# Prompt attention of a two-layer decoder trunk: the order in which query tiles are taken

## The chip, the cores and the metric

The kernel runs on one core of a Trainium2 chip. The metric is the time of one execution in device microseconds (us). The names of the engines in the profile: PE is TensorE (matrix multiplies and transposes), PEld its weight loads, DVE is VectorE, ACT is ScalarE, POOL is GpSimd, SP is SyncE.

## The reference

One inference step of a two-layer decoder for a prompt of 1024 tokens and 8 sample tokens. Layer 0 is a matrix-memory mixer with a pooling mixer, layer 1 is multi-head latent attention; each is followed by a squared-ReLU MLP. The part that matters here is the attention of the prompt in layer 1: 8 heads, causal, over 1024 positions. Cut to that:

```python
def mla_attend(q_lat, q_pe, keys_c, keys_pe, q_pos, k_pos):
    s = (einsum('bthr,bsr->bhts', q_lat, keys_c) + einsum('bthd,bsd->bhts', q_pe, keys_pe)) * MLA_SCALE
    s = jnp.where(k_pos[None, :] <= q_pos[:, None], s, -jnp.inf)
    pr = jax.nn.softmax(s, axis=-1)
    return einsum('bhts,bsr->bthr', pr, keys_c)
```

## The kernel before

The program goes through its stages one after the other: input projection, matrix memory, output projection, MLP, then layer 1 with its projections, the prompt attention, the attention of the sample tokens, output projection, and a second MLP. Every engine has its own list of instructions, written by hand and executed in that order; semaphores join the lists. There is no scheduler that could change an order.

The prompt attention takes the 8 heads in 4 pairs (`pair(i)`, one function on each of TensorE, VectorE and ScalarE; pair 0 is written out, pairs 1 to 3 are a loop). Each pair first makes its queries, keys and values, then attends. A head has 8 query tiles of 128 tokens; tile t sees t+1 key blocks of 128, so tile 0 is the smallest (128 columns) and tile 7 the largest (1024). A pair has 16 tiles, numbered m = 0 to 15. The work of tile m:

- `scores(m)`, TensorE, L2118 to L2122: five matmuls for each 512 key columns, into one of two score areas of PSUM (even m, odd m).
- `maxima(m)`, VectorE: the causal mask is added on the diagonal block (L1604), then the row maximum (L1606).
- `exps(m)`, ScalarE, L1088: the exponential with its row sum.
- `normalise(m)`, VectorE: reciprocal (L1613) and multiplication of the row (L1615).
- `transposes(m)`, TensorE, L2131: t+1 blocks of 128x128, in groups of up to 4 blocks, a group in one of two PSUM banks.
- `copies(m)`, ScalarE, L1096: each group is copied to SBUF.
- `values(c)`, TensorE, L2141 and L2143: for tiles 2c and 2c+1 together, probabilities times values; its length follows the larger of the two tiles.
- `output(c)`, VectorE, L1621: the result is copied out of PSUM.

TensorE's list is `scores(0)`, and then for every m: `scores(m+1)`, `transposes(m)`, and from m = 2 on at every even m also `values(m/2-1)`; `values(7)` ends the pair. VectorE's list is `maxima(m)`, `normalise(m)`, and at every odd m from 3 on `output((m-3)/2)`. ScalarE's is `exps(m+1)` between `copies(m-1)` and `copies(m)`. So while VectorE and ScalarE take tile m through mask, maximum, exponential and normalisation, TensorE may do no more than what its list has before `transposes(m)`, which is the scores of tile m+1; then it has to wait for `normalise(m)`.

Before the change tile m of a pair is tile t = m mod 8 of head m div 8: both heads go 0 to 7.

Of the kernel before, what the change touches and what calls it, by code (L numbers as in the profile page):

```python
# [16 lines left out]
P = 128  # L17
# [34 lines left out]
NPT = SEQ // P  # L52
# [46 lines left out]
PJ, PJ_S, PJ_L = 28, 25, 16  # L99

GROUPS = [[(f, min(4, t + 1 - f)) for f in range(0, t + 1, 4)] for t in range(NPT)]
GBASE = [sum(len(GROUPS[j % NPT]) for j in range(m)) for m in range(2 * NPT + 1)]
GPAIR = GBASE[-1]


# [23 lines left out]
def build(nc, a, o):  # L129
    with ExitStack() as ctx:  # L130
# [142 lines left out]
        PT = [tz(NPT, 2, P) for _ in range(2)]  # L273
# [563 lines left out]
        def _(act):  # L837
# [210 lines left out]
            def pair(i):  # L1048
                j = 0

                def evacuate(unit, dst, src, scale=1.0):
                    nonlocal j
                    act.wait_ge(sem("pj_mm"), i * PJ + (unit + 1))
                    act.activation(dst, src, ACT.Copy, scale=scale).then_inc(sem("pj_s"), 1)
                    j += 1
                for b in range(NB):
                    evacuate(b, qpe[:, blk(b)], bank[b % 4][:, 0:TB], SCALE)
                for h in range(2):
                    for b in range(NB):
                        v = 3 + 3 * h + b  # L1060
                        if b == NB - 1:
                            act.wait_ge(sem("pj_mm"), i * PJ + (v + 1))
                            act.activation(qsm[:, h, :], bank[v % 4][:, TB - NS:TB], ACT.Copy, scale=SCALE)
                        evacuate(v, qh[h][:, blk(b)], bank[v % 4][:, 0:TB], SCALE)
                for h in range(2):
                    for b in range(NB):
                        v = 9 + 3 * h + b
                        evacuate(v, kh[h][:, blk(b)], bank[v % 4][:, 0:TB])
                evacuate(15, ukT, bank[15 % 4].rearrange("p (r h n) -> p r h n", r=2, h=2))
                for t in range(NPT):  # L1070
                    v = 19 + t
                    evacuate(v, Vp[:, t, :], bank[v % 4][:, 0:2 * P])
                evacuate(27, qlat[:, :, ds(i * 2, 2), :], bank[27 % 4][:, 0:32].rearrange("p (r h b) -> p r h b", r=2, h=2))
                assert j == PJ_S
                if isinstance(i, int):
                    for n in range(NPT + 1):
                        rows = P if n < NPT else NS
                        act.wait_ge(sem("lat_t"), n + 1)
                        wait(act, f"lat_out{n % 2}", 32 * (n // 2))
                        act.copy(ltok[n % 2][0:rows, :], bank[6 + n % 2][0:rows, 0:KVR + ROPE]).then_inc(sem("lat_tok"), 1)  # L1080

                def exps(m):
                    n = i * 16 + m
                    L = (m % NPT + 1) * P
                    act.wait_ge(sem("att_mx"), n + 1)
                    wait(act, "att_tg", i * GPAIR + (GBASE[m - 1] if m else GBASE[15] - GPAIR))
                    wait(act, "att_rd", n - 1)
                    act.activation(pr[m % 2][:, 0:L], psum[:, m % 2 * 1024:m % 2 * 1024 + L], ACT.Exp, bias=nmx[:, m % 2:m % 2 + 1],  # L1088
                                   accum_out=den[:, m % 2:m % 2 + 1]).then_inc(sem("att_e"), 1)

                def copies(m):
                    for g, (first, count) in enumerate(GROUPS[m % NPT]):
                        gi = GBASE[m] + g
                        act.wait_ge(sem("att_tg"), i * GPAIR + (gi + 1))
                        wait(act, "att_pv", i * NPT + (m // 2 - 1))
                        act.copy(PT[m // 2 % 2][:, first:first + count, m % 2, :], bank[4 + gi % 2][:, 0:count * P].rearrange("p (k t) -> p k t", t=P))\  # L1096
                           .then_inc(sem("att_pt"), 1)

                exps(0)
                for m in range(16):  # L1100
                    if m + 1 < 16:
                        if m > 0:
                            copies(m - 1)
                        exps(m + 1)
                    else:
                        copies(m - 1)
                copies(15)
# [72 lines left out]
        def _(dve):  # L1180
# [381 lines left out]
            def pair(i):  # L1562
# [34 lines left out]

                def maxima(m):
                    n = i * 16 + m
                    t = m % NPT  # L1600
                    at = m % 2 * 1024
                    dve.wait_ge(sem("att_s"), n + 1)
                    diag = psum[:, at + t * P:at + (t + 1) * P]
                    dve.tensor_tensor(diag, diag, causal, ALU.add).then_inc(sem("att_mask"), 1)  # L1604
                    dve.wait_ge(sem("att_mask"), n + 1)
                    dve.tensor_reduce(nmx[:, m % 2:m % 2 + 1], psum[:, at:at + (t + 1) * P], AX.X, ALU.max, negate=True)\  # L1606
                       .then_inc(sem("att_mx"), 1)

                def normalise(m):
                    n = i * 16 + m  # L1610
                    L = (m % NPT + 1) * P
                    dve.wait_ge(sem("att_e"), n + 1)
                    dve.reciprocal(rden[:, m % 2:m % 2 + 1], den[:, m % 2:m % 2 + 1]).then_inc(sem("att_rd"), 1)  # L1613
                    dve.wait_ge(sem("att_rd"), n + 1)
                    dve.tensor_scalar(pr[m % 2][:, 0:L], pr[m % 2][:, 0:L], rden[:, m % 2:m % 2 + 1], None, ALU.mult)\  # L1615
                       .then_inc(sem("att_p"), 1)

                def output(c):
                    dve.wait_ge(sem("att_pv"), i * NPT + (c + 1))
                    t = 2 * c % NPT  # L1620
                    dve.tensor_copy(oT[:, ds(i * 2 + 2 * c // NPT, 1), t * P:(t + 2) * P], bank[6 + c % 2][:, 0:2 * P].unsqueeze(1))\  # L1621
                       .then_inc(sem("att_o"), 1)

# [141 lines left out]
        def _(pe):  # L1765
# [289 lines left out]
            def pair(i):  # L2055
# [52 lines left out]
                pe.wait_ge(sem("pj_l"), i * PJ_L + PJ_L)  # L2108

                def scores(m):  # L2110
                    h, t = divmod(m, NPT)
                    wait(pe, "att_e", i * 16 + (m - 1))
                    at, L = m % 2 * 1024, (t + 1) * P
                    r = slice(ROPE * h, ROPE * (h + 1))
                    for c in range(0, L, 512):
                        e = min(L, c + 512)
                        out, q = psum[:, at + c:at + e], slice(t * P, (t + 1) * P)
                        pe.matmul(out, qh[h][:, q], kh[h][:, c:e], start=True, stop=False)  # L2118
                        pe.matmul(out, qh[h][:, q], khl[h][:, c:e], start=False, stop=False)
                        pe.matmul(out, qhl[h][:, q], kh[h][:, c:e], start=False, stop=False)  # L2120
                        pe.matmul(out, qrope[h][:, q], krope[:, c:e], start=False, stop=False)
                        mm = pe.matmul(out, qrope[h][r, q], krope_low[r, c:e], start=False, stop=True)  # L2122
                    mm.then_inc(sem("att_s"), 1)

                def transposes(m):
                    pe.wait_ge(sem("att_p"), i * 16 + (m + 1))
                    for g, (first, count) in enumerate(GROUPS[m % NPT]):
                        gi = GBASE[m] + g
                        wait(pe, "att_pt", i * GPAIR + (gi - 1))
                        for k in range(count):  # L2130
                            mm = pe.transpose(bank[4 + gi % 2][:, k * P:(k + 1) * P],  # L2131
                                              pr[m % 2][:, (first + k) * P:(first + k + 1) * P], ident)
                        mm.then_inc(sem("att_tg"), 1)

                def values(c):
                    t = 2 * c % NPT
                    wait(pe, "att_o", i * NPT + (c - 1))
                    pe.wait_ge(sem("att_pt"), i * GPAIR + GBASE[2 * c + 2])
                    v = Vp[:, :, 2 * c // NPT * P:(2 * c // NPT + 1) * P]
                    for k in range(t + 1):  # L2140
                        pe.matmul(bank[6 + c % 2][:, 0:2 * P], v[:, k, :], PT[c % 2][:, k, :, :].rearrange("p a t -> p (a t)"),  # L2141
                                  start=(k == 0), stop=False)
                    pe.matmul(bank[6 + c % 2][:, P:2 * P], v[:, t + 1, :], PT[c % 2][:, t + 1, 1, :], start=False, stop=True)\  # L2143
                        .then_inc(sem("att_pv"), 1)
# [179 lines left out]
```

## Time and profile before

| | us |
|---|---|
| median of three runs (lowest, highest) | 2781.76 (2780.49, 2782.83) |
| the profiled execution | 2774.59 |
| its span, from the first instruction to the last | 2772.8 |
| TensorE busy in the span | 2647.7 (95%) |
| prompt attention, all four pairs with their projections (1377.2 to 1737.0 in the span, the first projection excepted) | 359.8 |

The profiled execution is 7.2 us shorter than the median. Differences are worked out inside the profiled execution and then added to the median. Times in rows are counted from the start of the span. A window row gives a stretch's length and in it each engine's busy time; its figure PEclk is TensorE's clock as granted, 1.00 for 2.4 GHz and 0.50 for 1.2 GHz. A timeline row stands for one instruction or a few alike (x count); the time in square brackets is how long its engine stood idle before it, and for whom.

### The profile page before, as it was taken

Reading aid. Unit: us, or ns where it says so; the run is one execution under the profiler, and the core shown is the slowest. Engines: PE = TensorE matmul, PEld = TensorE weight load, DVE = VectorE, ACT = ScalarE, POOL = GpSimd, SP = SyncE. Lnnn points to the kernel's source line nnn. Section 1 sums busy time; section 2 is a strip of 40 time slices with the busy share of each in tenths; the row PEclk is TensorE's granted clock in tenths of the full one; section 3 lists DMA queues with packets and bytes.
Section 4 is the critical chain, followed back from the end, with each engine's and each line's share of the span. In section 5 each row is a group of like instructions: output and inputs, shape, how many; then the busy total and the mean of one; then the engine's idle time right before and its main releaser. Section 6 shows DMA issues by size and latency. Waiting matters only on the chain.

```text
span 2772.8 us, 42435 instructions
## 1 busy us (share of the span) xinstructions
PE 2647.7 (95%) x16925; PEld 2441.8 (88%) x16925; DVE 1131.3 (41%) x2070; ACT 605.1 (22%) x1308; POOL 814.6 (29%) x433
## 2 busy tenths in 40 slices
PE   8999479999999999999999999898989999999998
PEld 8999466899999999999667667677989999999998
DVE  4446543422222222254545435456662232223224
ACT  3003541200110011131233333352220011101113
POOL 1007401333333333323000000334553333333330
PEclk9999799999999999999999999999999999999999
DMA  3124301211111111111100000884221111111101
GB/s 95 47 72 130 99 16 38 69 46 46 46 49 49 45 45 45 38 53 27 38 1 20 19 0 32 284 278 118 59 62 46 53 46 45 45 45 45 45 30 61
DMA packets 191166, 168.60 MB, mean 61 GB/s; under 512 B 16037, under 2 KB 180135, under 8 KB 186830
## 3 DMA queue, kind: packets, MB, share of 16 engines
q1 hardware_dynamic: 172926, 115.33, 14.1%
q0 software_dynamic: 7584, 41.98, 4.3%
q10 hardware_dynamic: 10551, 9.83, 1.1%
q8 instruction: 73, 1.20, 0.2%
q14 instruction: 32, 0.25, 0.0%
HBM read 157.97 MB, written 9.36 MB: 60 GB/s over the span
## 4 chain that ended last, share of the span: by engine, by line
PE 73%; issue 16%; DVE 5%; ACT 1%; SPq 1%; POOL 1%; DMA 1%; PEld 1%; POOLq 0%; DVEq 0%; PEldq 0%; ACTq 0%
PE psum L1976 26%; PE psum L1992 25%; PE psum L1815 7%; PE psum L506 4%; PE psum L2178 2%; PE psum L2016 2%; PE psum L2268 2%; SPq L533 1%; PE psum L2190 1%; PE psum L2213 1%; DVE Zr L429 1%; PEld psum L1771 1%; DVE M L437 1%; DVE M L1722 1%; POOL M L730 0%
## 5 line engine op out<-in xcount | busy, mean ns | idle before, releaser
L1493 DVE TENSOR_TENSOR X<-psum,X 128x344 f32<-128x344 f32 x384 | 197.7, 516 | 472.6 <-PE psum L1992 472.6
L1976 PE MATMUL psum<-Gr,Mr 128*128 128x344 f32 x1536 | 368.3, 321 | 8.7 <-DVE Zr L429 8.7
L1992 PE MATMUL psum<-Zr 128*128 128x344 f32 x2304 | 365.9, 320 | 1.2 <-DVE X L1493 1.2
L1992 PE MATMUL psum<-Zr,Mr 128*128 128x344 f32 x2304 | 365.7, 320 | 0.0
L1976 PE MATMUL psum<-Gr,Zr 128*128 128x344 f32 x1536 | 365.4, 320 | 0.0
L1992 PEld LDWEIGHTS psum<-Zr 128*128 128x128 f32 x2304 | 363.4, 188 | 1.5 <-DVE X L1493 1.5
L1992 PEld LDWEIGHTS psum<-Zr,Mr 128*128 128x128 f32 x2304 | 363.5, 188 | 0.0
L1021 ACT ACTIVATE Zr<-M 128x344 fp32r<-128x344 f32 x192 | 94.5, 492 | 1180.1 <-DVE M L1481 1180.1
L765 POOL TENSOR_TENSOR Mr<-W,ones 128x1024 fp32r<-128x1024 f32 x72 | 141.1, 1960 | 585.5 <-PE psum L1976 216.5
L765 POOL TENSOR_TENSOR Zr<-W,ones 128x1024 fp32r<-128x1024 f32 x75 | 147.1, 1961 | 516.4 <-PE psum L1992 232.9
L1976 PEld LDWEIGHTS psum<-Gr,Mr 128*128 128x128 f32 x1536 | 267.2, 189 | 9.7 <-DVE Zr L429 9.4
L1976 PEld LDWEIGHTS psum<-Gr,Zr 128*128 128x128 f32 x1536 | 265.9, 188 | 0.0
L1976 PE MATMUL psum<-Zr,Mr 128*128 128x344 f32 x768 | 246.4, 321 | 0.0
L1976 PE MATMUL psum<-Zr 128*128 128x344 f32 x768 | 245.7, 320 | 0.0
L1815 PE MATMUL psum<-Gr,Wr 128*128 128x344 f32 (+1 forms) x1008 | 241.2, 321 | 1.5 <-DVE Wr L1212 1.3
L1481 DVE SCALAR_TENSOR_TENSOR M<-psum,rstd 128x344 f32<-128x344 f32 x192 | 99.1, 516 | 323.3 <-PE psum L1976 323.1
L506 PE MATMUL psum<-Z,W 128*128 128x344 f32 x768 | 223.3, 453 | 2.4 <-DVE Mr L1572 1.7
L506 PEld LDWEIGHTS psum<-Z,W 128*128 128x128 f32 x768 | 145.5, 190 | 78.6 <-DVE Mr L1572 2.2
L1484 DVE TENSOR_TENSOR Zr<-M,Zr 128x344 fp32r<-128x344 f32 x192 | 124.6, 649 | 181.8 <-ACT M L1022 181.8
L767 POOL TENSOR_TENSOR Zr<-W,Zr 128x1024 fp32r<-128x1024 f32 x75 | 187.1, 2494 | 5.9
L767 POOL TENSOR_TENSOR Mr<-W,Mr 128x1024 fp32r<-128x1024 f32 x72 | 181.6, 2523 | 5.6
L1815 PEld LDWEIGHTS psum<-Gr,Wr 128*128 128x128 f32 (+1 forms) x1008 | 170.4, 183 | 5.9 <-DVE Wr L1212 1.8
(363 smaller groups left out, 3579.5 us busy)
## 6 DMA issues: line engine op xcount, KB each, us to landing
W<-in_w_up SPq DMA_DIRECT2D x64, 512.0 KB, 4.0
W<-in_w_down SPq DMA_DIRECT2D x64, 512.0 KB, 3.5
W<-in_w_in SPq DMA_DIRECT2D x26, 512.0 KB, 4.0
W<-in_w_out SPq DMA_DIRECT2D x20, 512.0 KB, 3.7
Z<-in_x_prompt SPq DMA_DIRECT2D x8, 512.0 KB, 6.9
M<-kq_scratch ACTq DMA_DIRECT2D x8, 512.0 KB, 4.1
out_y_p<-Z SPq DMA_DIRECT2D x8, 512.0 KB
M<-decay_scratch SPq DMA_DIRECT2D x6, 512.0 KB, 3.6
```

What stands on the lines that cost most here:

```text
L506: mm = pe.matmul(out, w, rhs(k), start=(k == 0), stop=(k == len(weights) - 1))
L765: pool.tensor_tensor(wh, raw, ones[:, 0:1].to_broadcast([P, D]), ALU.mult).then_inc(sem("mlp_hi"), 1)
L767: pool.tensor_tensor(wl, raw, wh.bitcast(F32), ALU.subtract).then_inc(sem("mlp_split"), 1)
L1021: act.activation(hh[layer][:, m, blk(b)], rt[v % 2], ACT.Square).then_inc(sem("mlp_hh"), 1)
L1481: dve.scalar_tensor_tensor(out=rt[v % 2], in0=bank[v % DBANKS][:, 0:TB], scalar=0.0, in1=rstd[:, blk(b)], op0=ALU.max, op1=ALU.mult).then_ ...
L1484: dve.tensor_tensor(hl[layer][:, m, blk(b)], rs[v % 2], hh[layer][:, m, blk(b)].bitcast(F32), ALU.subtract)\
L1493: dve.tensor_tensor(x[:, m, blk(b)], bank[v % DBANKS][:, 0:TB], x[:, m, blk(b)], ALU.add)\
L1815: mm = pe.matmul(bank[v % DBANKS][0:rows, 0:TB], w[:, k, 0:rows], r[:, k, blk(b)], start=(k == 0 and c == 0), stop=(k == KD - 1 and c == 2))
L1976: mm = pe.matmul(bank[v % DBANKS][:, 0:TB], w[:, k, :], r[:, k, blk(b)], start=(k == 0 and c == 0), stop=(k == KD - 1 and c == 2))
L1992: mm = pe.matmul(bank[v % DBANKS][:, 0:TB], w[:, k, :], r[:, k, blk(b)], start=(k == 0 and c == 0), stop=(k == KH - 1 and c == 2))
L2016: mm = pe.matmul(bank[v % DBANKS][:, 0:TB], w_[:, k, :], r[:, k, blk(b)], start=(k == 0 and c == 0), stop=(k == KD - 1 and c == 2))
L2178: mm = pe.transpose(bank[t % 4][:, k * P:(k + 1) * P], src, ident)
```

## The change

A table TILE gives the tile of each of the 16 places of a pair: 7, 6, ... 0 for the first head, 0, 1, ... 7 for the second. Every place that said m mod 8 now asks the table, and so do the counts of groups (GBASE). As a pair of tiles of the first head now comes with the larger tile first, `copies` files a tile by its own number's parity, and `values` and `output` take the smaller of the two. Counts of instructions, shapes, buffers and semaphores stay; lines from L102 on move down by one, so that scores are L2119 to L2123 after the change, transposes L2132 and values L2142 and L2144.

```diff
 GROUPS = [[(f, min(4, t + 1 - f)) for f in range(0, t + 1, 4)] for t in range(NPT)]
-GBASE = [sum(len(GROUPS[j % NPT]) for j in range(m)) for m in range(2 * NPT + 1)]
+TILE = list(range(NPT - 1, -1, -1)) + list(range(NPT))
+GBASE = [sum(len(GROUPS[TILE[j]]) for j in range(m)) for m in range(2 * NPT + 1)]
...
                 def exps(m):
                     n = i * 16 + m
-                    L = (m % NPT + 1) * P
+                    L = (TILE[m] + 1) * P
...
                 def copies(m):
-                    for g, (first, count) in enumerate(GROUPS[m % NPT]):
+                    for g, (first, count) in enumerate(GROUPS[TILE[m]]):
...
-                        act.copy(PT[m // 2 % 2][:, first:first + count, m % 2, :], bank[4 + gi % 2][:, 0:count * P].rearrange("p (k t) -> p k t", t=P))\
+                        act.copy(PT[m // 2 % 2][:, first:first + count, TILE[m] % 2, :], bank[4 + gi % 2][:, 0:count * P].rearrange("p (k t) -> p k t", t=P))\
...
                 def maxima(m):
-                    t = m % NPT
+                    t = TILE[m]
...
                 def normalise(m):
-                    L = (m % NPT + 1) * P
+                    L = (TILE[m] + 1) * P
...
                 def output(c):
-                    t = 2 * c % NPT
+                    t = min(TILE[2 * c], TILE[2 * c + 1])
...
                 def scores(m):
-                    h, t = divmod(m, NPT)
+                    h, t = m // NPT, TILE[m]
...
                 def transposes(m):
-                    for g, (first, count) in enumerate(GROUPS[m % NPT]):
+                    for g, (first, count) in enumerate(GROUPS[TILE[m]]):
...
                 def values(c):
-                    t = 2 * c % NPT
+                    t = min(TILE[2 * c], TILE[2 * c + 1])
```

TensorE's list near the beginning of a pair, before: between the transposes of tile 0 (one block) and of tile 1 (two blocks) stand the scores of the tile after, with 384 columns (Zr, Mr and Wr are the queries and keys, cst the identity matrix).

```order
L2131 MATMUL psum<-cst,Z 128x128
L2118 MATMUL psum<-Zr 128x384
L2119 MATMUL psum<-Mr,Zr 128x384
L2120 MATMUL psum<-Zr,Mr 128x384
L2121 MATMUL psum<-Mr 128x384
L2122 MATMUL psum<-Zr,Mr 128x384
L2131 MATMUL psum<-cst,Z 128x128 x2
```

The same place after the change: the transposes of tile 7, the scores of tile 5 (512 and 256 columns) and the transposes of tile 6.

```order
L2132 MATMUL psum<-cst,Z 128x128 x8
L2119 MATMUL psum<-Zr 128x512
L2120 MATMUL psum<-Mr,Zr 128x512
L2121 MATMUL psum<-Zr,Mr 128x512
L2122 MATMUL psum<-Mr 128x512
L2123 MATMUL psum<-Zr,Mr 128x512
L2119 MATMUL psum<-Zr 128x256
L2120 MATMUL psum<-Mr,Zr 128x256
L2121 MATMUL psum<-Zr,Mr 128x256
L2122 MATMUL psum<-Mr 128x256
L2123 MATMUL psum<-Zr,Mr 128x256
L2132 MATMUL psum<-cst,Z 128x128 x7
```

So the scores that TensorE does while tile m passes through VectorE and ScalarE belong to a tile one larger in the rising order, and to one smaller in the falling order.

ScalarE's list at the change of heads, before: the exponential of head 0's largest tile, then that of head 1's smallest, and only then the copies of the large tile.

```order
L1088 ACTIVATE Z,M<-psum,M 128x1024
L1096 COPY Z<-psum 128x4x128
L1096 COPY Z<-psum 128x3x128
L1088 ACTIVATE Z,M<-psum,M 128x128
L1096 COPY Z<-psum 128x4x128 x2
L1088 ACTIVATE Z,M<-psum,M 128x256
```

The same place after the change: two smallest tiles follow each other, with tile 1 on either side.

```order
L1089 ACTIVATE Z,M<-psum,M 128x256
L1097 COPY Z<-psum 128x3x128
L1089 ACTIVATE Z,M<-psum,M 128x128
L1097 COPY Z<-psum 128x2x128
L1089 ACTIVATE Z,M<-psum,M 128x128
L1097 COPY Z<-psum 128x128
L1089 ACTIVATE Z,M<-psum,M 128x256
```

The large tiles of head 0, with the longest values of that head, have moved from the end of the head to the opening of the pair.

## Rows read from the trace of the kernel before

**Rows 1.** The page, engines: busy us, share of the span, instructions
```profile
PE 2647.7 (95%) x16925; PEld 2441.8 (88%) x16925; DVE 1131.3 (41%) x2070; ACT 605.1 (22%) x1308; POOL 814.6 (29%) x433
```

**Rows 2.** Windows, pairs 0 to 3: first scores to mask of place 10; last, rest
```profile
1377.21:1411.01 33.80, 33.46 (x153) 24.92 (x154) 17.55 (x44) 13.81 (x35) 0.00 (x0) 0.90 0.15 41
1475.86:1510.83 34.97, 33.57 (x153) 24.65 (x154) 17.37 (x44) 12.30 (x33) 0.00 (x0) 0.90 0.14 39
1575.86:1609.31 33.45, 32.20 (x153) 23.75 (x154) 17.45 (x44) 12.30 (x33) 0.00 (x0) 0.95 0.14 39
1674.27:1707.49 33.22, 32.08 (x153) 23.42 (x154) 17.46 (x45) 12.30 (x33) 0.00 (x0) 0.95 0.00 0
...
1707.49:1734.78 27.29, 24.55 (x120) 17.94 (x120) 12.98 (x28) 10.05 (x23) 4.00 (x4) 1.00 0.26 96
```

**Rows 3.** Timeline of TensorE, pair 3: start, us, line, tiles, shape, count, idle
```profile
1674.27 0.32 PE L2118 MATMUL psum<-Zr 128*128 128x128 f32 x1 [0.57 <-ACT M L1054]
...
1677.14 0.32 PE L2131 MATMUL psum<-cst,Z 128*128 128x128 f32 x1 [0.97 <-DVE Z L1615]
...
1682.06 0.60 PE L2141 MATMUL psum<-Z 128*128 128x256 f32 x2
...
1682.63 0.48 PE L2118 MATMUL psum<-Zr 128*128 128x512 f32 x1
...
1684.99 0.66 PE L2131 MATMUL psum<-cst,Z 128*128 128x128 f32 x4
...
1693.54 0.48 PE L2118 MATMUL psum<-Zr 128*128 128x512 f32 x1
...
1696.62 0.98 PE L2131 MATMUL psum<-cst,Z 128*128 128x128 f32 x7
1697.44 2.32 PE L2141 MATMUL psum<-Z 128*128 128x256 f32 x10
...
1699.74 0.30 PE L2118 MATMUL psum<-Zr 128*128 128x128 f32 x1
...
1700.62 1.09 PE L2131 MATMUL psum<-cst,Z 128*128 128x128 f32 x8
1701.46 0.37 PE L2118 MATMUL psum<-Zr 128*128 128x256 f32 x1
...
1702.50 0.33 PE L2131 MATMUL psum<-cst,Z 128*128 128x128 f32 x1
1702.86 3.29 PE L2141 MATMUL psum<-Z 128*128 128x256 f32 x14
...
1706.12 0.42 PE L2118 MATMUL psum<-Zr 128*128 128x384 f32 x1
...
1707.38 0.44 PE L2131 MATMUL psum<-cst,Z 128*128 128x128 f32 x2
```

**Rows 4.** Timeline of VectorE, pair 3, for tile 0, an output and tile 7
```profile
1700.74 0.29 DVE L1604 TENSOR_TENSOR psum<-psum,cst 128x128 f32<-128x128 f32 x1
...
1702.08 0.29 DVE L1615 TENSOR_SCALAR Z<-Z,M 128x128 f32<-128x128 f32 x1
...
1719.33 0.42 DVE L1621 COPY G<-psum 128x256 f32 x1
...
1724.97 0.30 DVE L1604 TENSOR_TENSOR psum<-psum,cst 128x128 f32<-128x128 f32 x1 [0.25 <-PE psum L2122]
...
1728.00 0.75 DVE L1615 TENSOR_SCALAR Z<-Z,M 128x1024 f32<-128x1024 f32 x1
```

**Rows 5.** Windows with the clock at half, one in each pair's opening
```profile
1377.21:1384.29 7.08, 7.01 (x21) 5.29 (x22) 3.15 (x10) 3.19 (x9) 0.00 (x0) 0.50 0.65 169
1479.86:1486.69 6.83, 6.59 (x18) 4.55 (x19) 3.84 (x11) 2.24 (x8) 0.00 (x0) 0.50 0.27 84
1578.85:1582.27 3.42, 3.42 (x10) 2.49 (x11) 1.79 (x5) 0.99 (x4) 0.00 (x0) 0.50 0.82 245
1677.84:1681.25 3.41, 3.41 (x10) 1.78 (x9) 1.96 (x6) 1.52 (x6) 0.00 (x0) 0.50 0.00 0
```

## The prediction

> **What bounds the kernel now.** I read the page first: TensorE is busy for 95% of the span [rows 1], so time is lost or won where TensorE has to wait or runs at half clock. Then I cut each pair's attention at the mask of place 10 (head 1, tile 2). From there on both orders have the same instructions with the same neighbours, 27.29 us in pair 3, and the next pair's projections begin behind the same last `values`; what the change is worth must appear before that cut. The first parts are 33.80, 34.97, 33.45 and 33.22 us [rows 2], 135.44 together, and in them TensorE is busy for all but 0.3 to 1.4 us. That hides two losses: a matmul row's busy time is longer at half clock, and each pair has a stretch at half clock in its opening, 7.08, 6.83, 3.42 and 3.41 us long [rows 5].
>
> Next the timelines of pair 3. VectorE and ScalarE form one chain per tile: mask, maximum, exponential, reciprocal, normalise. From mask to the end of normalise tile 0 takes 1702.08 + 0.29 − 1700.74 = 1.63 us and tile 7 takes 1728.00 + 0.75 − 1724.97 = 3.78 [rows 4], so 0.307 more for each tile: 1.94, 2.24, 2.55, 2.86, 3.17 and 3.47 for tiles 1 to 6. The chain of place m+1 starts when that of m has ended and when TensorE has finished scores(m+1). The distance of two masks is therefore the larger of two sums: A, TensorE's transposes(m−1), values if there are any, and scores(m+1); and B, the chain of tile m.
>
> **TensorE's durations**, each the distance of two starts [rows 3]. Scores: tile 0 1700.62 − 1699.74 = 0.88; tile 1 1702.50 − 1701.46 = 1.04; tile 2 1707.38 − 1706.12 = 1.26; tile 4 1684.99 − 1682.63 = 2.36; tile 7 1696.62 − 1693.54 = 3.08. A block of 512 columns is 2.36 − 0.88 = 1.48 (tile 3), so tile 5 is 1.48 + 1.04 = 2.52 and tile 6 1.48 + 1.26 = 2.74. A transpose is (1701.46 − 1700.62) / 8 = 0.105. Values, by the smaller tile: 0.57 for tile 0 (1682.63 − 1682.06), 2.30 for tile 4 (1699.74 − 1697.44), 3.26 for tile 6 (1706.12 − 1702.86), and about 1.44 for tile 2, the middle of the first two. When the chain came last, transposes start 1702.50 − 1702.37 = 0.13 after normalise, which A has to carry; a mask follows its scores by 1700.74 − 1700.62 = 0.12.
>
> **The change, step by step.** It adds and removes no instruction, and it moves none past a DMA: the weight loads and page gathers wait on counts that are reached at the same tiles. It changes who stands beside whom.
>
> Before, the opening (scores of tile 0 and the hop) is 1.00; then ten steps: 1.63 (B), 1.94 (B), 2.24 (B), 3.38, 2.94, 4.70, 3.71, 3.92, 1.88, 4.63 (all A). Sum 31.97. The fifth step as a sample: 4 transposes 0.42 + scores of tile 5 2.52 = 2.94 against a chain of 2.86.
>
> After, the opening is 3.08 + 0.12 = 3.20. Then:
> - places 0, 1, 2 (tiles 7, 6, 5): B 3.78 against scores of tile 6 at 2.74; A 0.84 + 0.13 + 2.52 = 3.49; B 3.17 against 3.10.
> - place 3 (tile 4): 6 transposes and the hop 0.76, values of tile 6 3.26, scores of tile 3 1.48, A = 5.50.
> - place 4: B 2.55 against 0.53 + 1.26 = 1.79.
> - place 5: A 0.55 + 2.30 + 1.04 = 3.89. Place 6: B 1.94 against 0.32 + 0.88.
> - place 7: A 0.34 + 1.44 + 0.88 = 2.66. Place 8: B 1.63 against 0.11 + 1.04.
> - place 9: B 1.94 and an output copy 0.36 (0.42 [rows 4], its end overlapped) = 2.30 against 2.07.
>
> Sum 34.11, 2.14 more than before by the same rule. The reason is plain: falling, the scores that TensorE may do ahead belong to a smaller tile than the one in the chain, so TensorE waits 1.0 at place 0, 0.8 at places 4 and 6, 0.5 at place 8; rising, they belong to a larger one and cover the chain. The start of a pair also waits longer: 3.20 instead of 1.00 before any mask, and then 1.0 in place of the 0.97 seen [rows 3].
>
> The rule misses small waits: it says 31.97 where pair 3 took 33.22, of which some is the clock. For after I take 34.5 at full clock, between 34.1 (nothing missed) and 35.4 (all 1.25 missed again). Against the measured parts that is +0.7, −0.5, +1.05, +1.3 for pairs 0 to 3, together +2.6; the ends are 4 × 34.1 − 135.4 = +1.0 and +6.2.
>
> **The clock.** In pair 0 the clock is at half already when the scores begin, and TensorE was busy for 7.01 of the 7.08 us until it rose [rows 5]. After the change the 20 longest score matmuls begin there. If the clock rises after half of that time, 3.5 us at half speed lose 1.75; if it stays 7.08, the scores of tile 7 take nearly twice 3.08 and the chain starts about 2.4 late, the rest of the loss lying under the chain of 3.78. I take 2.0. In pairs 1 to 3 the clock fell after TensorE had idled in front of the first scores (0.57) and again behind the second (0.97) [rows 3]; the new opening idles in the same two places, but with 5.8 us of matmuls between them, and it has waits around the two small tiles that were not there. What a fall costs: pair 1 had 3.4 us more at half clock than pair 3 and took 34.97 − 33.22 = 1.75 more; the ends are 0 (under a wait) and 3.4 (6.83 at half speed, nothing hidden). I take a chance of 0.4 in each of three pairs at 1.75, 2.1 in all.
>
> A page of the Trainium skill speaks against this loss. "TensorE: Matmul & The Clock Gate", in "Part 1: The HAM clock gate", says that "the default state is throttled, and activity releases the throttle". By that the denser opening should hold the clock in pairs 1 to 3 and win it back sooner in pair 0: the sum without the 2.1 and with 1.75 for pair 0 is +4.4. The trace agrees so far as every fall stands behind an idle stretch.
>
> **Sum.** 2.6 + 2.0 + 2.1 = 6.7, say +7: the profiled execution would go from 2774.59 to 2781.6, and the median, which is 7.2 above it, from 2781.76 to 2788.8, 0.25% slower.
>
> **Rivals.**
> - The clock holds. Long matmuls at the opening keep 2.4 GHz in pairs 1 to 3; only the rule's loss and 1.75 in pair 0 remain, +4.4, 2786, within what can be told from no change. For it: the falls of pairs 1 to 3 sit behind two tiles that leave TensorE idle for 0.97. Against it: the same two waits remain.
> - The middle loses the clock. Places 4 to 9 have four waits in about 15 us where TensorE had almost none, with tiny matmuls between them. A fall of 6.8 us there in every pair at 1.75 to 2.3, with the opening's falls staying, makes +14, 2796. For it: three such waits were enough in the openings of before. Against it: values of 2.30, 1.44 and 0.57 stand between.
> - Faster. The half clock of the openings costs its full half, 6.8 of the 13.66 us in pairs 1 to 3 [rows 5], the new order frees all three openings of it, and the waits of the falling head cost under 0.3 in a pair because they lie where TensorE would have stood anyway: −6.8 + 1.2 = −5.6, 2776. It decides from the point where the first part falls under 32.1 in pairs 1 to 3. Against it: the rule puts the part at 34.1 with the clock full, and pair 3 with 3.41 us at half took 33.22.
>
> **How the numbers follow.** Chances: forecast 0.60 (its own range +4 to +11), clock holds 0.24, middle loses the clock 0.10, faster 0.06. This kernel's measurement tells 0.2%, about 5.6 us, from no change. An eighth of the forecast's own case lies under that, so slower 0.60 − 0.07 + 0.10 = 0.63, within 0.31, faster 0.06. The range reaches from the low ends (+1.0, with 1.0 for the half clock of pair 0 hidden but for what it cost before and no falls: about +2) to the middle rival's +14 with a little beyond: 2783 to 2797.
>
> **What would show it.** Windows from a pair's first scores to the mask of place 10 should be 34.1 to 35.4 us where the clock is full throughout, and 36 to 37 in pair 0; the first mask 3.2 after the first scores at full clock; TensorE waiting for L1616 about 1.0 before the transposes of place 0 and about 0.8 before those of places 4 and 6 (with place m+1's scores done), and hardly anywhere else in the falling head; values of tile 6 behind the transposes of place 2. The part after the cut should stay 27.0 to 27.3. The forecast is wrong if these parts are 33.5 or less at full clock, if pair 0 loses nothing, or if the rest of the program moves by more than 2 us.

## The result and the profile after

The changed kernel takes 2788.76 us (median of 11 runs, 2786.37 to 2790.32), the kernel before 2781.94 beside it (11 runs, 2774.72 to 2785.84). The ratio is 1.0025, 95% interval 1.0017 to 1.0033: slower by 6.8 us. The profiled execution took 2789.85 us, 15.3 more than that of before; 1.7 of it lies ahead of the attention, 6.7 in it, and 6.9 behind it.

The page of the changed kernel, engines, shows almost nothing [rows 1]: busy time counts a half-clock matmul as busy and hides what a wait costs.

```profile
PE 2649.2 (95%) x16925; PEld 2445.2 (88%) x16925; DVE 1129.5 (41%) x2070; ACT 604.9 (22%) x1308; POOL 811.8 (29%) x433
```

Windows of the changed kernel, pairs 0 to 3 from the first scores to the mask of place 10, then the rest of pair 3, then the two stretches at half clock in pairs 0 and 3:

```profile
1378.92:1414.86 35.94, 32.28 (x153) 23.71 (x154) 17.40 (x44) 13.81 (x35) 0.00 (x0) 0.94 0.15 39
1479.71:1514.57 34.86, 30.66 (x153) 22.73 (x154) 17.39 (x44) 12.30 (x33) 0.00 (x0) 1.00 0.13 38
1579.63:1614.48 34.85, 30.65 (x153) 22.72 (x154) 17.39 (x44) 12.30 (x33) 0.00 (x0) 1.00 0.13 38
1679.49:1715.88 36.39, 32.20 (x153) 23.94 (x154) 17.38 (x44) 12.30 (x33) 0.00 (x0) 0.95 0.00 0
1715.88:1743.17 27.29, 24.55 (x120) 17.96 (x120) 12.96 (x28) 10.05 (x23) 3.99 (x4) 1.00 0.26 96
1378.92:1383.04 4.12, 4.12 (x8) 2.60 (x9) 0.00 (x0) 1.51 (x2) 0.00 (x0) 0.50 0.42 109
1686.82:1690.23 3.41, 3.41 (x12) 2.64 (x12) 1.95 (x4) 2.06 (x4) 0.00 (x0) 0.50 0.00 0
```

Against [rows 2] the four first parts are +2.14, −0.11, +1.40 and +3.17, together +6.60; the last part is 27.29 in both. Pairs 1 and 2, which had 6.83 and 3.42 us at half clock [rows 5], now have none, and still pair 2 is 1.4 longer: the loss is waiting. The plainest comparison is pair 1 in a second profile of the kernel before (its other rows stand under the experiments), where it kept its full clock as it does here:

```profile
1476.96:1509.72 32.76, 30.76 (x153) 22.70 (x154) 17.28 (x44) 12.32 (x33) 0.00 (x0) 1.00 0.15 41
```

TensorE is busy for 30.76 us there and for 30.66 after the change; it stands idle for 2.00 and for 4.20. The whole difference, 2.1 us, is idle time.

The timeline of TensorE in pair 1 of the changed kernel shows where it stands (columns as in [rows 3]):

```profile
1479.71 0.50 PE L2119 MATMUL psum<-Zr 128*128 128x512 f32 x1 [0.57 <-ACT M L1055]
...
1486.98 1.09 PE L2132 MATMUL psum<-cst,Z 128*128 128x128 f32 x8 [1.28 <-DVE Z L1616]
...
1493.77 0.87 PE L2132 MATMUL psum<-cst,Z 128*128 128x128 f32 x6 [0.23 <-ACT Z L1097]
1494.47 3.19 PE L2142 MATMUL psum<-Z 128*128 128x256 f32 x14
...
1501.94 0.65 PE L2132 MATMUL psum<-cst,Z 128*128 128x128 f32 x4 [0.95 <-DVE Z L1616]
...
1507.87 0.43 PE L2132 MATMUL psum<-cst,Z 128*128 128x128 f32 x2 [0.98 <-DVE Z L1616]
...
1512.33 0.32 PE L2132 MATMUL psum<-cst,Z 128*128 128x128 f32 x1 [0.76 <-DVE Z L1616]
```

Four waits for the normalised row, before the transposes of places 0, 4, 6 and 8, add up to 3.97 us. At places 0, 4 and 6 the scores of the next tile, smaller by one, are done before the chain is. Place 8 is tile 0 of the second head, and the scores ahead belong to the larger tile 1; the kernel before had no idle time there [rows 3], since the eight transposes of tile 7 stood in front, and these have moved to the opening. In pair 3 the clock fell behind the first of the four waits, as its timeline shows: the same eight transposes took 1.92 instead of 1.09 us.

```profile
1686.75 1.92 PE L2132 MATMUL psum<-cst,Z 128*128 128x128 f32 x8 [1.27 <-DVE Z L1616]
```

The opening, by VectorE's first mask in pairs 0 and 1 of the changed kernel:

```profile
1383.93 0.30 DVE L1605 TENSOR_TENSOR psum<-psum,cst 128x128 f32<-128x128 f32 x1 [5.07 <-PE psum L2123]
1482.91 0.30 DVE L1605 TENSOR_TENSOR psum<-psum,cst 128x128 f32<-128x128 f32 x1 [4.03 <-PE psum L2123]
```

It comes 5.01 us after the first scores in pair 0 (half clock) and 3.20 in pair 1.

The 6.9 us behind the attention are mostly one stage, the output projection of layer 1. Its window after, and in the profile of before:

```profile
1930.75:2031.16 100.41, 97.46 (x594) 97.03 (x595) 64.07 (x66) 20.56 (x31) 51.40 (x23) 0.93 0.20 58
```

```profile
1922.15:2016.78 94.63, 91.67 (x595) 91.30 (x596) 64.65 (x66) 20.69 (x31) 54.74 (x23) 1.00 0.21 62
```

Same work, 5.8 us apart, clock 0.93 against 1.00. In the changed kernel the clock fell twice in this stage:

```profile
1956.48:1963.31 6.83, 6.04 (x22) 5.92 (x23) 2.20 (x6) 0.00 (x0) 0.00 (x0) 0.50 0.25 73
1966.72:1973.55 6.83, 6.83 (x27) 6.83 (x28) 0.23 (x1) 4.74 (x5) 6.75 (x4) 0.50 0.26 77
```

The first fall came inside this wait of TensorE, in the stage's timeline; the second had no wait of 0.2 us or more in the 9 us before it:

```profile
1957.27 0.48 PE L2243 MATMUL psum<-cst,M 64*128 64x64 f32 x2 [2.95 <-DVE M L1726]
```

Before has the same wait in its timeline, as long, and the clock did not fall in that execution:

```profile
1948.68 0.34 PE L2242 MATMUL psum<-cst,M 64*128 64x64 f32 x2 [2.95 <-DVE M L1725]
```

### The profile page after: what moved, and what is told of

Same layout as the page of the kernel before. It is cut to its first block, busy times and chain, and to the rows that moved or that the text cites. A ratio compares the mean times of both kernels' runs of the same rounds, so it can differ in the third digit from the quotient of the medians.

```text
span 2788.1 us, 42429 instructions
## 1 busy us (share of the span) xinstructions
PE 2649.2 (95%) x16925; PEld 2445.2 (88%) x16925; DVE 1129.5 (41%) x2070; ACT 604.9 (22%) x1308; POOL 811.8 (29%) x433
## 4 chain that ended last, share of the span: by engine, by line
PE 73%; issue 16%; DVE 5%; ACT 1%; SPq 1%; DMA 1%; POOL 1%; PEld 1%; POOLq 0%; DVEq 0%; PEldq 0%; ACTq 0%
PE psum L1977 26%; PE psum L1993 25%; PE psum L1816 7%; PE psum L507 4%; PE psum L2179 2%; PE psum L2017 2%; PE psum L2269 2%; SPq L534 1%; PE psum L2191 1%; PE psum L2214 1%; DVE Zr L430 1%; DVE M L438 1%; DVE M L1723 1%; PEld psum L1772 1%; DMA W<-in_w_in 0%
```

## The experiments

Theory W, the prediction's: at full clock the loss is the waiting of a falling head, since the scores done ahead belong to a smaller tile. Rival O: the loss comes from opening with the largest tile, whose scores nothing overlaps. Beside both stands the clock: how much it gives back or takes, and whether the 6.9 us behind the attention belong to the change (rival B). Below, a pair's part runs from its first scores to the end of its last output copy; timed ratios are against the kernel before, run beside. In the diffs the order of the change is shown as the removed line where only TILE differs.

**Both kernels profiled a second time.** No edit.

> The kernel before, profiled a second time. A pair's attention part is the time from its first scores to its last output copy: 60.83, 62.28, 60.69, 60.51 us in the first profile, 244.3 in all. Theory A (the loss of the change is in the attention part alone, and the rest of the program varies from execution to execution): the parts add up to 244 to 246 again, and the rest of the span may differ from the first profile by several us, since the output projection behind the sample attention then has falls of the clock that the first profile did not have. Rival B (the change also slows the stages behind it, 6.9 us between the end of attention and the end of the span): the span stays within 2 us of 2772.8 and the stages behind attention within 1 us of 1038.0.

> The changed kernel, profiled a second time. Its attention parts were 62.96, 62.20, 62.15 and 63.68 us, 251.0 in all. Theory A: at full clock a pair takes 62.2 again, and only pairs with a stretch at half clock more; sum 249 to 253. The stages behind attention, 1044.9 in the first profile, may come out anywhere from 1038 to 1046. Rival B: they stay at 1044 to 1046.

Before took 2781.55 us, after 2788.18. Pairs 0 to 3 and the output projection of before again, windows:

```profile
1378.08:1439.14 61.06, 58.65 (x275) 43.36 (x276) 30.54 (x72) 23.92 (x58) 0.00 (x0) 0.94 0.08 23
1476.96:1537.03 60.07, 55.90 (x275) 41.20 (x276) 30.27 (x72) 22.39 (x56) 0.00 (x0) 1.00 0.08 23
1574.74:1636.36 61.62, 58.31 (x275) 42.85 (x276) 30.45 (x72) 22.39 (x56) 0.00 (x0) 0.94 0.08 21
1674.07:1737.13 63.06, 59.23 (x272) 43.22 (x272) 30.44 (x72) 22.39 (x56) 3.99 (x4) 0.92 0.11 42
1925.60:2023.26 97.66, 94.71 (x594) 94.28 (x595) 64.94 (x66) 20.56 (x31) 54.09 (x23) 0.97 0.21 60
```

Here pair 1 kept its clock (60.07) and pair 3 had 10.24 us at half clock (63.06); in the first profile pair 1 was the longest (62.28) and pair 3 had 60.51. The attention's four parts are 244.34 and 245.81 us in the two profiles of before, 251.02 and 250.70 in those of after: +4.9 to +6.7. What lies behind the attention moved by 4.6 us between two executions of the same code (1038.0 and 1042.6), and was 1044.9 and 1044.3 after the change. So most of its 6.9 us can arise without any change. The 1044.3 alone would fit rival B as well as theory A; the filled kernels below decide.

**Large tiles first, rising inside each two; and small first, falling inside each two.** Two kernels, each with one of the added lines:

```diff
-TILE = list(range(NPT - 1, -1, -1)) + list(range(NPT))
+TILE = [6, 7, 4, 5, 2, 3, 0, 1] + list(range(NPT))
+TILE = [1, 0, 3, 2, 5, 4, 7, 6] + list(range(NPT))
```

> First head 6, 7, 4, 5, 2, 3, 0, 1, second head 0 to 7: the large tiles open the pair as in the change, but inside each two the tile rises. Theory W (the loss comes from the scores that TensorE does ahead being those of a smaller tile than the one in the chain, which is decided inside the twos): by the rule of the larger of two sums a pair comes to 0.1 to 0.2 us more than before at full clock, 60.4 against 62.2 for the change; the whole kernel within 0.1% of before but for the half clock of pair 0. Rival O (the loss comes from opening with the largest tiles, whose first mask comes 2.9 us after the first scores): a pair takes 62 or more, as in the change, the kernel 0.2 to 0.3% slower than before.

> First head 1, 0, 3, 2, 5, 4, 7, 6, second head 0 to 7: the pair opens with the small tiles as before, but inside each two the tile falls. Theory W: by the rule 1.9 us more than before in a pair at full clock, about 62.1; the kernel 0.2 to 0.3% slower than before. Rival O: a pair stays at 60.2 to 60.8 plus what the clock costs, and the kernel within 0.1% of before.

Large twos first: 2779.88 us, ratio 0.9998 [0.9985, 1.0010]. Falling in twos: 2797.29 us, ratio 1.0061 [1.0040, 1.0083]. Pairs 1 and 2 of the first:

```profile
1478.74:1539.31 60.57, 55.81 (x275) 41.33 (x276) 30.35 (x72) 22.36 (x56) 0.00 (x0) 1.00 0.08 23
1577.02:1637.58 60.56, 55.80 (x275) 41.33 (x276) 30.35 (x72) 22.35 (x56) 0.00 (x0) 1.00 0.08 22
```

Pairs 1 and 2 of the second:

```profile
1481.03:1546.39 65.36, 59.89 (x275) 43.96 (x276) 30.45 (x72) 22.38 (x56) 0.00 (x0) 0.92 0.08 21
1584.10:1649.02 64.92, 59.53 (x275) 43.86 (x276) 30.44 (x72) 22.37 (x56) 0.00 (x0) 0.92 0.07 20
```

The opening with tile 6 (first mask after 2.90 us) costs little: 60.56 at full clock against 60.07, where the change takes 62.2. Falling by one inside every two, with a small opening, is the slowest order of all. Its pairs took about 65, not the rule's 62.1, since every pair stayed at half clock for 10.24 us or more (13.93 in pair 0); none ran at full clock, so the 62.1 itself is not tested. Like with like: pair 3 of before in the second profile, with the same 10.24 us at half clock, took 63.06, and pairs 1 to 3 here took 65.36, 64.92 and 64.81, 1.8 to 2.3 more, where the rule has 1.9. The two kernels together decide for W against O.

**The heads exchanged: rising, then falling.**

```diff
-TILE = list(range(NPT - 1, -1, -1)) + list(range(NPT))
+TILE = list(range(NPT)) + list(range(NPT - 1, -1, -1))
```

> First head 0 to 7, second head 7 to 0: the falling head stands second. Theory W (falling inside the twos makes TensorE wait, 2.0 us in a head at full clock): the second head loses about 2.0 us, and the end of the pair gains about 2.1 since the last values are those of tile 0 (0.57 us) and not of tile 6 (3.26), with shorter waits before them; a pair takes 60.0 us at full clock where before takes 60.1, the kernel within 0.15% of before unless the clock falls around the small tiles at the end, which would add up to 0.2%. Rival O (only opening with the largest tile costs): there is no such opening, the gain at the end stays, a pair takes about 58, and the kernel is 0.2 to 0.3% faster than before.

2787.92 us, ratio 1.0026 [1.0014, 1.0038]. Pairs 1 and 2:

```profile
1476.61:1536.75 60.14, 55.38 (x275) 41.09 (x276) 30.39 (x72) 22.35 (x56) 0.00 (x0) 1.00 0.08 23
1574.50:1637.74 63.24, 59.36 (x275) 43.71 (x276) 30.59 (x72) 22.35 (x56) 0.00 (x0) 0.92 0.08 21
```

At full clock a pair takes 60.14, W's 60.0 and not O's 58, and the four take 244.92, as in the kernel before. Yet the median is 7 us above, 0.26%, where W had 0.15%, and more only if the clock fell around the small tiles at the end of a pair, which it did not in this profile. The profile has the surplus behind the attention: 1046.8 us against 1038.0 and 1042.6 in before. At the end of the attention TensorE, VectorE and ScalarE wait until POOL has issued the first page gathers of the sample attention (L387 before, L388 here), and POOL starts them when the last scores of pair 3 are done. POOL's first gather and TensorE's first page transposes, in the timelines of before:

```profile
1725.22 1.06 POOL L812 DMA_INDIRECT M<-in_cache_latent,idx  x1 [421.24 <-PE psum L2122]
1735.16 1.97 PE L2178 MATMUL psum<-cst,M 128*128 128x128 f32 x16 [0.95 <-POOLq L387]
```

The same with the heads exchanged:

```profile
1731.58 1.06 POOL L813 DMA_INDIRECT M<-in_cache_latent,idx  x1 [426.81 <-PE psum L2123]
1743.26 3.67 PE L2179 MATMUL psum<-cst,M 128*128 128x128 f32 x16 [7.61 <-POOLq L388]
```

With tile 7 last, the work behind the last scores covers the gathers' start but for 0.95 us; with tile 0 last there is little such work, and TensorE waits 7.61 us. The change ends on tile 7 as before does and waits 0.87. What the exchanged heads gain at the end of pair 3 they lose here, and more; the expectation had put this wait at nothing. The profiled execution (2784.85) is below the median, so how the median's 7 us divide is not shown.

**An order built by the rule.** Inside twos it rises, and large twos stand where they cover each other's chains; the second kernel (second added line) differs in its opening.

```diff
-TILE = list(range(NPT - 1, -1, -1)) + list(range(NPT))
+TILE = [0, 1, 4, 5, 6, 7, 2, 3] + [2, 3, 6, 7, 4, 5, 0, 1]
+TILE = [4, 5, 6, 7, 2, 3, 0, 1] + [2, 3, 6, 7, 4, 5, 0, 1]
```

> First head 0, 1, 4, 5, 6, 7, 2, 3, second head 2, 3, 6, 7, 4, 5, 0, 1: always rising inside the twos, and ending on small tiles. By theory W's rule of the larger of two sums a pair takes 57.8 us at full clock, 2.3 less than before and 4.4 less than the change, since TensorE's waits shrink from 6.0 to 3.7 us a pair; the kernel 0.2 to 0.4% faster than before. Rival O: it opens with tile 0 as before, so only the end changes, about 2 us a pair or 0.3%; the two differ in where the gain lies: W has 0.4 to 0.9 us of it inside the first head. If the clock falls in every opening as it does before, both lose 1 to 2 us a pair.

> First head 4, 5, 6, 7, 2, 3, 0, 1, second head 2, 3, 6, 7, 4, 5, 0, 1: rising inside the twos, opening with tiles 4 and 5. Theory W: 57.8 us a pair at full clock, as the other mixed order, since the later first mask (2.5 instead of 1.0 us) is paid back by shorter waits behind it; and as TensorE idles less in the opening, fewer falls of the clock in pairs 1 to 3: kernel 0.3 to 0.45% faster than before. Rival O: opening with a large tile costs 1.5 us a pair against the other mixed order, kernel 0.05 to 0.2% faster than before.

2781.47 us, ratio 1.0008 [0.9996, 1.0019], and 2778.00 us, ratio 0.9994 [0.9985, 1.0003]. Pairs 0 and 1 of the first:

```profile
1378.11:1442.14 64.03, 62.75 (x275) 46.03 (x276) 30.76 (x72) 23.88 (x58) 0.00 (x0) 0.86 0.08 22
1479.95:1538.13 58.18, 55.50 (x275) 41.15 (x276) 30.58 (x72) 22.35 (x56) 0.00 (x0) 1.00 0.09 24
```

The rule's 57.8 for a pair is met within 0.4 (58.18), 1.9 under the order of before. But pair 0 lay at half clock for 17.35 us, and the 6.0 us by which the attention is shorter all the same (238.3 against 244.3) are not in the median. In the profile 1046.4 us lie behind the attention, 8.4 more than in the first profile of before: this order too ends on tile 0, and TensorE waits 5.40 us for the gathers (0.95 before); the output projection took 97.6 us instead of 94.6.

Pairs 1 and 3 of the second kernel:

```profile
1476.03:1534.27 58.24, 55.60 (x275) 41.26 (x276) 30.66 (x72) 22.38 (x56) 0.00 (x0) 1.00 0.09 24
1667.91:1728.38 60.47, 57.90 (x272) 42.65 (x272) 30.77 (x72) 22.39 (x56) 3.93 (x4) 0.94 0.05 18
```

Opening with tile 4 costs nothing at full clock (58.24 against 58.18), as W says and O does not. In time it is W's miss: 0.06% faster instead of 0.3 to 0.45%. In its profile pair 0 had 10.51 us at half clock (61.60 us long) and pair 3 6.83, and TensorE waits 5.58 us for the gathers.

**The clock held.** TensorE gets matmuls that nobody reads, where it would stand in front of the openings and behind the scores of place 1. A kernel with them is called filled.

```diff
+            def filler(cols, count=1):
+                for _ in range(count):
+                    pe.matmul(bank[5][:, 0:cols], ident, cst[:, 0:cols], start=True, stop=True)
...
+                    filler(256)
                     wait(pe, "lat_tok", n - 1)
...
+                if not isinstance(i, int):
+                    filler(256)
                 pe.wait_ge(sem("pj_s"), i * PJ_S + PJ_S)
...
                     latents()
+                    filler(256, 3)
...
                         scores(m + 1)
+                    if m == 0:
+                        filler(512)
                     transposes(m)
```

In the change, in the order by the rule (mixed), and in the kernel before:

> The changed kernel with extra matmuls that nobody reads, on the identity and a table of constants, into a free PSUM bank: one of 256 columns before each latent transpose and three before the first scores in pair 0, one of 256 where pairs 1 to 3 wait before the first scores, one of 512 in the wait before the transposes of place 0. If the half clock is what pair 0 (2.1 us over a full-clock pair before) and pair 3 (1.5 over pairs 1 and 2) lose, pair 0 falls from 35.8 to 34.9 to 35.2 us up to the mask of place 10, pair 3 from 36.4 to 34.9, and the kernel is 1.5 to 3 us faster than the change. If the loss were the order alone, the parts stay at 35.8 and 36.4, and the kernel gets slower by what the extra matmuls do not hide, up to 2 us.

> The mixed order (0, 1, 4, 5, 6, 7, 2, 3 and 2, 3, 6, 7, 4, 5, 0, 1) with the same extra matmuls as in the filled change. Theory W with the clock: no stretch at half clock in any pair's attention, 58.0 us for each of pairs 1 to 3 and 57.2 to 58.0 for pair 0, 232 in all, where before has 244 to 246; the kernel 0.35 to 0.5% faster than before. If the extra matmuls cost as much as they save, 235 to 238 as in the mixed order without them, and within 0.2% of before.

> The kernel before with the extra matmuls of the filled change. If the half clock in the openings is all that sets a pair before apart from its time at full clock (60.1 us), the four parts add up to 239 to 241 instead of 244.3 and 245.8, and the kernel is 0.1 to 0.2% faster than before; against the filled change (247.5) the order alone then costs 7 to 8 us, 2.0 a pair. If the extra matmuls cost time themselves, the parts stay at 243 or more.

No pair of the three lost the clock. Pairs 0 and 1 of the filled change, and pair 0 up to the mask of place 10:

```profile
1376.84:1438.03 61.19, 56.56 (x278) 41.32 (x278) 30.37 (x72) 24.09 (x58) 0.00 (x0) 1.00 0.09 25
1475.85:1538.09 62.24, 56.91 (x277) 41.52 (x278) 30.37 (x72) 22.39 (x56) 0.00 (x0) 1.00 0.08 22
1376.84:1410.99 34.15, 31.55 (x156) 22.92 (x156) 17.38 (x44) 14.02 (x35) 0.00 (x0) 1.00 0.15 43
```

Pairs 0 and 1 of the filled kernel before:

```profile
1378.47:1438.16 59.69, 56.56 (x278) 41.37 (x278) 30.23 (x72) 24.09 (x58) 0.00 (x0) 1.00 0.09 25
1475.97:1535.98 60.01, 56.88 (x277) 41.51 (x278) 30.24 (x72) 22.39 (x56) 0.00 (x0) 1.00 0.08 23
```

And of the filled mixed order:

```profile
1377.37:1435.18 57.81, 56.37 (x278) 41.37 (x278) 30.57 (x72) 24.06 (x58) 0.00 (x0) 1.00 0.10 26
1473.00:1531.08 58.08, 56.46 (x277) 41.45 (x278) 30.57 (x72) 22.35 (x56) 0.00 (x0) 1.00 0.09 23
```

The same busy time of TensorE to 0.5 us a pair, three lengths: only the order differs. Four pairs are 239.79 (before), 247.54 (change) and 232.04 (mixed): the order of the change costs 7.75 us with the clock at full in both, 1.94 a pair. Timed: change 2785.13, ratio 1.0014 [1.0005, 1.0023]; before 2777.19, ratio 0.9993 [0.9980, 1.0007]; mixed 2772.20, ratio 0.9976 [0.9964, 0.9987]. Each median less that of before timed beside it, filled change and filled before are 4.2 + 4.2 = 8.4 us apart; the ratios differ by 0.0021, which is 5.8 us, and their intervals overlap a little. The time agrees with the 7.75, no closer than that.

Behind the attention the filled change has 1038.4 us and filled before 1045.1, the other way round than without the extra matmuls. So the order of the change does not of itself lengthen the stages behind it, which speaks against rival B. The filled mixed order met its 232 in the attention, but not its 0.35 to 0.5% in time (0.24): it waits 5.79 us for the gathers behind pair 3. Filled before, expected 0.1 to 0.2% faster, is not clear of no change.

**The wait in the output projection filled too**, with the mixed order and alone in the kernel before.

```diff
                 if v == 7:
+                    for _ in range(3):
+                        pe.matmul(bank[7], ident, cst[:, 0:512], start=True, stop=True)
                     merged_transposes()
```

> As the filled mixed order, and three extra matmuls of 512 columns in the output projection, where TensorE waits 2.95 us for the merged sample attention. Theory A (the rest of the span varies by up to 12 us from execution to execution because the clock falls, or does not, behind that wait): time from that stage's start to the second MLP 94.6 us in every execution, as in the fastest profiles so far, the kernel 3 to 6 us faster than without, and its times within 4 us of each other where they spread over 12. Rival: the stage takes 97 to 100 us as in most profiles, the spread stays.

> The kernel before with three extra matmuls of 512 columns in the output projection's wait of 2.95 us and no other edit. Theory A: the stage takes 94.6 us, the times of this kernel spread over less than 6 us and its median lies 3 to 6 us under that of before, 2775 to 2778. Rival: the spread of the times comes from elsewhere and stays 10 us and more.

Mixed with all fillers: 2769.04 us (2768.06 to 2772.16), ratio 0.9963 [0.9950, 0.9975], the fastest of these kernels; its 9 runs lie within 4.1 us, where the 33 of before beside it span 14. The 11 runs of the changed kernel lay within 4.0 without any extra matmul, so the narrow spread alone does not show that the wait was its cause. Its output projection:

```profile
1916.43:2011.07 94.64, 94.25 (x601) 92.37 (x601) 64.66 (x66) 20.68 (x31) 54.76 (x23) 1.00 0.21 62
```

Before with this filler alone: 2781.39 us, ratio 1.0002 [0.9990, 1.0014], 10 runs over 10.4 us as the rival has it, and the stage lost the clock all the same. Its window, the timeline of the matmuls at which the clock fell, and the stretch at half clock:

```profile
1926.16:2023.92 97.76, 97.37 (x600) 95.49 (x601) 64.07 (x66) 20.55 (x31) 51.40 (x23) 0.97 0.21 60
...
1956.83 4.42 PE L2250 MATMUL psum<-M,Z 128*128 128x8 f32 x32
...
1959.47:1966.30 6.83, 6.83 (x27) 6.83 (x28) 0.23 (x1) 4.75 (x5) 6.75 (x4) 0.50 0.27 77
```

So covering this one wait does not by itself hold the clock. The fall inside the wait is gone; the one that is left came later, while TensorE ran 32 matmuls of 8 columns, and in the changed kernel the second fall came in the same stretch. Why the clock held there in the other program is open: before (first profile) and the filled change also took 94.6 us, without this filler, so one profile does not show that the filler did it.

## Why the prediction was right

**Mechanism.** The larger-of-two-sums rule held. Between the masks of pair 1 the ten steps took 3.86, 3.70, 3.10, 5.69, 2.47, 4.07, 1.86, 2.91, 1.55 and 2.45 us; the rule had 3.78, 3.49, 3.17, 5.50, 2.55, 3.89, 1.94, 2.66, 1.63 and 2.30. The four steps that TensorE leads are 0.18 to 0.25 longer, the others within 0.15. The waits came at the places named, each 0.15 to 0.3 longer than foreseen, with a small one (0.23) at place 2 that was not. The reason given, scores of a smaller tile done ahead, fits the waits at places 0, 4 and 6; the wait at place 8 comes from the large tile that no longer stands before it. The rule's difference between the orders, 2.14 a pair, measured 1.94 with the clock held, and 34.86 − 32.76 = 2.10 between two pairs that kept it unfilled.

**Sizes of the three terms.** Full clock: 34.85 in pairs 1 to 3 and 34.15 in pair 0 (filled change), where the prediction had 34.5 for each, so 3 × 34.85 + 34.15 − 135.44 = +3.3 instead of +2.6. Pair 0: 35.94 − 34.15 = +1.8 instead of +2.0; its first mask alone came 5.01 − 3.20 = 1.8 late, and its clock came back after 4.12 us, between the 3.5 and 7.08 that were weighed. Falls in pairs 1 to 3: one, in pair 3, 36.39 − 34.85 = +1.5, instead of 2.1 by chance. The sum is 6.6 against 6.7; errors of +0.7, −0.2 and −0.6 cancel, so the agreement to 0.1 is luck, the order of size is not. So is the step from there to the median's 6.8: the profiled execution itself moved by 15.3.

**The rivals.** "Clock holds" was half right: in both profiles of the change pairs 1 and 2 opened without a fall, and pair 3 fell behind a wait of 1.27 and 1.29 us. The Trainium skill, in "TensorE: Matmul & The Clock Gate", "Part 1: The HAM clock gate", says that activity releases the throttle. Two pairs of three agree; but pair 1 of before kept its clock in the second profile with the old opening, so it is not shown that the denser opening did it. "The middle loses the clock" did not happen in either profile. "Faster" needed parts under 32.1. Its condition on the clock came true in two of three openings, but the waits cost 2 us a pair, not 0.3.

**The sign that failed.** The prediction called itself wrong if the rest of the program moved by more than 2 us; it moved in the profile by 1.7 ahead of the attention and 6.9 behind it. That bound was set as if one execution repeated another. It does not: the kernel before moves behind the attention by 4.6 by itself, and the filled kernels have the longer rest on the side of before. Whether a part of the median's 6.8 comes from there is not settled: with before's two profiles the attention accounts for 4.9 to 6.7 of it. What is shown is that the order costs 7.75 in the attention with the clock held, and 5.8 (by the ratios) to 8.4 (by the medians) in time. Another sign, 36 to 37 us for the first part of pair 0, was just missed with 35.94.

**The clock's net part.** Against the filled versions before lost 244.34 − 239.79 = 4.6 us to half clock in the attention (6.0 in the second profile), after 251.02 − 247.54 = 3.5 (3.2). So in these profiles the changed kernel lost 1.1 to 2.9 us less to the clock; the waits take more.

## What to carry to other kernels

In a software pipeline of unequal tiles ask which tile's work is done ahead: it should be the longer one. The falling order waited at steps that the rising one covers, and large tiles may still come first if they rise inside their twos. Ask also what the last tile hides from the stage behind: the orders that end on small tiles gained in the attention and then waited 5.4 to 7.6 us for page gathers. A better order pays only if the waits that remain don't cost the clock; cheap matmuls in them held it in the attention here, one such filler in the output projection did not, so look at the granted clock stage by stage. And profile the unchanged kernel twice before a sign is set on what the rest of the program does.

## What the runs showed of the hardware

The same code loses the clock at different places from one execution to the next: pair 1 of before had 6.83 us at half clock in one profile and none in the other. The Trainium skill says in "TensorE: Matmul & The Clock Gate", "Part 1: The HAM clock gate", of the slow matmuls at a kernel's start, that their number varies from run to run, since the gate's window does not start with the kernel. Here the half clock inside a kernel varies from run to run; no run shows the reason. In the output projection the loss came in steps: 94.6 us with no half clock, about 97.7 with 6.8 us of it, 100.4 with 13.7. Of the 14 profiles three had the first length, three the second, seven the third, and the exchanged heads, with 3.4 us, 96.16. This can make up to 6 of the 14 us over which the runs of before are spread; its own two profiles had the first two lengths.

The price of half clock was not the same everywhere: 3.41 us behind the first wait of pair 3 cost 1.5 us after the change, nearly half; 17.35 us in pair 0 of the mixed order cost 64.03 − 57.81 = 6.2, a good third; and 10.24 us in pair 3 of before (second profile) cost 63.06 − 60.06 = 3.0 against the filled one.
